# Recurrence steps in a staggered order over three engines, Fourier output kept by residue class, another order of opening and norms

## What was changed

Each step of ScalarE now begins with the `raw` chunk of two steps on and the gelu of the step before; gelu is computed for one chunk in every step instead of two chunks in four of the steps. `xf` blocks 4 to 7, `stage1`, `fold` and `stage2` are spread over steps 0 to 4 between the gates. ScalarE takes over the PSUM copies of `stage1`, `fold` and half of `stage2`, and the edge and pad scalings. VectorE works a step as close of the step before, input 0, squares 0 and 1, input 1, products and scans. The Fourier output `ft` is stored with the 64 tokens of a residue class (token modulo 32) next to each other, so the `stage2` copies write contiguous runs, and `merge_b` reads its moving operand with a step of 64 elements of 2 bytes. The first two sums of squares of layer 0 are done by matmuls with a matrix of ones, chunk by chunk. The weights of `xf` for layer 0 are loaded later. The norm ahead of the feed-forward part is placed one output chunk earlier, and the first two input blocks of that part are worked by bank, so that their first bank needs only the first 512 tokens. `merge_a` waits for each closed chunk by itself, `ffn_out` for each product by itself.

```diff
-GELU_AT = {1: [0, 1], 2: [2, 3], 4: [4, 5], 5: [6, 7]}
+FILL_A = {0: [("xf", 4), ("xf", 5)], 1: [("xf", 6), ("xf", 7)], 2: [("s1", 0), ("s1", 1)], 3: [("fold", 0), ("fold", 1)],
+          4: [("s2", 0, 0), ("s2", 0, 1)]}
+FILL_B = {2: [("s1", s_) for s_ in range(2, 8)], 3: [("fold", 2), ("fold", 3)],
+          4: [("s2", g_, f_) for g_ in range(1, 4) for f_ in range(2)]}
+
+
+def on_act(f):
+
+    return f[0] in ("s1", "fold") or (f[0] == "s2" and f[2] == 0)
 
...
 
+    def stat_first(pr):
+
+        ps = take("all", K.act, "ln", 0, 0, pr)
+        for m in range(8):
+            pe.wait_ge(K.act, "sq0", pr, m)
+            for qq in range(2):
+                ins = pe.e.matmul(ps[qq], lhsT=K.onesb[:], rhs=K.sqb[m % 2][:, qq * QW:(qq + 1) * QW], start=m == 0, stop=m == 7)
+            ins.then_inc(K.mm.sem, K.mm.tick("sq0", pr, m))
+        K.mm.also("stat", 0, 0, pr)
...
 
     def merge_a(l, m, p):
         s = K.slot_of(l, "merge", m)
-        pe.wait_ge(K.vec, "close", l, 7)
         ps = take("all", K.vec, "ma", l, m, p)
         for qq in range(2):
             q = 2 * p + qq
             for k in range(8):
+                pe.wait_ge(K.vec, "close", l, k)
                 ins = pe.e.matmul(ps[qq], lhsT=K.slot3[s][:, k, :], rhs=K.rg[:, k, q * QW:(q + 1) * QW], start=k == 0, stop=k == 7)
         ins.then_inc(K.mm.sem, K.mm.tick("ma", l, m, p))
 
...
+    def ffn_in_first(l, hf):
+
+        ps = {}
+        for qq in range(2):
+            pe.wait_ge(K.act, "h", l, 1, 2 * hf + qq, 7)
+            for j in range(2):
+                s = K.slot_of(l, "in", hf, j)
+                pe.wait_ge(K.ld[s], l, "in", hf, j)
+                for w in range(2):
+                    if qq == 0:
+                        ps[j, w] = take("all", *((K.act, "silu") if w == 0 else (K.vec, "uv")), l, hf, j)
+                    for k in range(8):
+                        ins = pe.e.matmul(ps[j, w][qq], lhsT=K.slot2[s][:, w, k, :], rhs=K.hq(k, 2 * hf + qq), start=k == 0, stop=k == 7)
+                    if qq == 1:
+                        ins.then_inc(K.mm.sem, K.mm.tick(("fu", "fv")[w], l, hf, j))
...
+        if l == 0:
+            stat_first(1)
         raw(l, 0, 0, "all")
-        stat(l, 0, 1)
+        raw(l, 1, 0, "all")
+        if l > 0:
+            stat(l, 0, 1)
...
         raw(l, 0, 1, "all")
-        xf(l, 4)
-        conv(l, 0, 0, "all")
-        conv(l, 0, 1, "all")
-        raw(l, 1, 0, "all")
         raw(l, 1, 1, "all")
-        xf(l, 5)
-        conv(l, 1, 0, "all")
-        conv(l, 1, 1, "all")
-        xf(l, 6)
-        raw(l, 2, 0, "all")
-        raw(l, 2, 1, "all")
-        xf(l, 7)
+        for c in range(2):
+            for p in range(2):
+                conv(l, c, p, "all")
+        for p in range(2):
+            raw(l, 2, p, "gate")
         for i in range(8):
             for d in range(2):
                 for p in range(2):
                     gate(l, i, d, 0, p)
-                    if i == 0:
-                        stage1(l, d * 2 + p)
             if i + 2 < 8:
                 for p in range(2):
                     conv(l, i + 2, p, "gate")
-            g = [(c, p) for c in GELU_AT.get(i, []) for p in range(2)]
-            for c, p in g[:2]:
-                gelu(l, c, p)
+            for f in FILL_A.get(i, []):
+                fills[f[0]](l, *f[1:])
             for d in range(2):
                 for p in range(2):
                     gate(l, i, d, 1, p)
-                    if i == 0:
-                        stage1(l, 4 + d * 2 + p)
-            if i == 1:
-                for rc in range(4):
-                    fold(l, rc)
-            for c, p in g[2:]:
-                gelu(l, c, p)
-            if i == 3:
-                for jg in range(4):
-                    for fp in range(2):
-                        stage2(l, jg, fp)
+            for f in FILL_B.get(i, []):
+                fills[f[0]](l, *f[1:])
             if i + 3 < 8:
                 for p in range(2):
                     raw(l, i + 3, p, "gate")
+            for p in range(2):
+                gelu(l, i, p)
...
+                if j == 0 and hf == 0:
+                    ffn_in_first(l, hf)
+                    K.mm.also("ring", l, "in", hf, 0)
+                elif j > 1 or hf > 0:
+                    ffn_in(l, hf, j)
...
+    def square_first(pr, m):
+        act.wait_ge(K.xin[pr][m], "x")
+        if m > 1 or pr > 0:
+            act.wait_ge(K.mm, "sq0", *((pr, m - 2) if m > 1 else (0, m + 6)))
+        act.e.activation(out=K.sqb[m % 2][:], in_=K.x(pr)[:, m, :], func=AF.Square).then_inc(K.act.sem, K.act.tick("sq0", pr, m))
+
...
             act.wait_ge(K.mm, "s2", l, 3, 1)
         act.e.activation(out=halves(K.rg[:, c, p * PW:(p + 1) * PW]), in_=K.pair("gelu", l, c, p), func=AF.Gelu_apprx_tanh, bias=K.plv(l, P_BIN + 8 + c)).then_inc(K.act.sem, K.act.tick("gelu", l, c, p))
 
+    def stage1(l, s):
+        act.wait_ge(K.mm, "s1", l, s)
+        if s >= 2:
+            act.wait_ge(K.s1w[s % 2], l, s - 2)
+        act.e.activation(out=K.s1t[s % 2][:], in_=K.pair("s1", l, s), func=AF.Identity).then_inc(K.act.sem, K.act.tick("s1", l, s))
+
+    def fold(l, rc):
+        act.wait_ge(K.mm, "fold", l, rc)
+        act.e.activation(out=halves(K.wff[:, rc, :]), in_=K.pair("fold", l, rc), func=AF.Identity).then_inc(K.act.sem, K.act.tick("fold", l, rc))
+
+    def stage2(l, jg, fp):
+        act.wait_ge(K.mm, "s2", l, jg, fp)
+        f = K.ft[:, 2 * fp:2 * fp + 2, :].rearrange("p f (r m) -> p f r m", r=32)
+        ps = K.pair("s2", l, jg, fp).rearrange("p f (r m) -> p f r m", m=64)
+        j0 = 4 * jg
...
-    for m in range(8):
-        square(0, -1, 1, m)
+        if n % 2 == 1:
+            square_first(1, n // 2)
     for l in range(L):
-        raw(l, 0, 0)
-        ln_exp(l, 0, 1)
+        if l == 0:
+            ln_exp(0, 0, 1)
+            raw(l, 0, 0)
+            raw(l, 1, 0)
+        else:
+            raw(l, 0, 0)
+            ln_exp(l, 0, 1)
+            raw(l, 1, 0)
...
+        for c in range(2):
+            raw(l, c, 1)
+        for c in range(2):
+            for p in range(2):
+                conv(l, c, p)
         for i in range(8):
-            g = [(c, p) for c in GELU_AT.get(i, []) for p in range(2)]
-            act.table(SET_GELU if g else SET_EXP)
+            act.table(SET_GELU)
+            if i + 2 < 8:
+                for p in range(2):
+                    raw(l, i + 2, p)
+            if i > 0:
+                for p in range(2):
+                    gelu(l, i - 1, p)
             for d in range(2):
                 for p in range(2):
                     tanh(l, i, d, 0, p)
             if i + 2 < 8:
                 for p in range(2):
                     conv(l, i + 2, p)
-            for c, p in g[:2]:
-                gelu(l, c, p)
+            for f in FILL_A.get(i, []):
+                if on_act(f):
+                    fills[f[0]](l, *f[1:])
             for d in range(2):
                 for p in range(2):
                     tanh(l, i, d, 1, p)
-            for c, p in g[2:]:
-                gelu(l, c, p)
+            for f in FILL_B.get(i, []):
+                if on_act(f):
+                    fills[f[0]](l, *f[1:])
             act.table(SET_EXP)
             for d in range(2):
                 kk = K.derv(l, D_KKH + d * 8 + i)
                 act.wait_ge(K.act, "tanh", l, i, d, 0, 1)
                 act.wait_ge(K.vec, "der", l)
                 act.e.activation(out=K.a(i, d)[:], in_=K.a(i, d)[:], func=AF.Exp, bias=kk, scale=kk).then_inc(K.act.sem, K.act.tick("exp", l, i, d))
-            if i + 3 < 8:
-                for p in range(2):
-                    raw(l, i + 3, p)
             act.table(SET_SQRT)
             for d in range(2):
                 act.wait_ge(K.vec, "asq", l, i, d)
                 act.e.activation(out=K.om(i, d)[:], in_=K.om(i, d)[:], func=AF.Sqrt, bias=K.q25t, scale=-0.25).then_inc(K.act.sem, K.act.tick("sqrt", l, i, d))
-        act.table(SET_EXP)
+                edge = K.a(i, d)[:].rearrange("p (s t) -> p s t", s=8)
+                edge = edge[:, 1:8, 0] if d == 0 else edge[:, 0:7, SEGW - 1]
+                act.e.activation(out=edge, in_=edge, func=AF.Identity, scale=K.misct[:, 0:1]).then_inc(K.act.sem, K.act.tick("edge", l, i, d))
+        act.table(SET_GELU)
+        for p in range(2):
+            gelu(l, 7, p)
...
+                square(l, 0, p, m)
+                if p == 1 and m == 0:
                     ln_exp(l, 1, 0)
-                if p == 1 and m >= 2:
-                    for n in range((m - 2) * 3, min((m - 1) * 3, 16)):
+                if p == 1 and m >= 1:
+                    for n in range((m - 1) * 3, min(m * 3, 16)):
                         apply(l, 1, 0, n)
...
-            dve.wait_ge(K.vec, "asq", l, i, d)
-            edge = a[:].rearrange("p (s t) -> p s t", s=8)
-            edge = edge[:, 1:8, 0] if d == 0 else edge[:, 0:7, SEGW - 1]
-            off = (M_FWD, M_BWD)[d]
```

(150 more changed lines are left out.)

60 lines of the change are left out of this document (16 added, 44 removed).

## What the kernel has to compute

```python
def block(x, mod, h0_f, h0_b, on_grid, ...):          # DEPTH = 4 layers, D_MODEL = D_RNN = 1024
    shift1, scale1, gate1, shift2, scale2, gate2 = mod
    h = rmsnorm(x, norm1_g) * (1.0 + scale1) + shift1
    z = h @ w_in + b_in                                # split into x_r, y_r, x_f, g_a, g_b
    x_r = depthwise_conv(x_r, conv_w, conv_b)
    rec, hf_last, hb_first = rglru_bidir(x_r, ...)
    out_a = (rec * jax.nn.gelu(y_r)) @ w_lru_out
    out_b = fourier_mix(x_f, on_grid) @ w_fnet_out
    x = x + gate1 * ((g_a * out_a + g_b * out_b) @ w_out)
    h2 = rmsnorm(x, norm2_g) * (1.0 + scale2) + shift2
    u, v = split(h2 @ ffn_w_in)                        # D_FF = 2816
    return x + gate2 * ((silu(u) * v) @ ffn_w_out), hf_last, hb_first

def rglru_direction(x, wa, ba, wx, bx, lam, h0, reverse):
    r = sigmoid(x @ wa + ba); i = sigmoid(x @ wx + bx) # per head of 256 channels
    log_a = -8.0 * r * softplus(-lam)
    a = exp(log_a)
    b = sqrt(-expm1(2.0 * log_a)) * (i * x)            # h0 enters at the first position
    return associative_scan(a, b)                      # h[t] = a[t] * h[t-1] + b[t]
```

## Where the time went without the edit

| | before |
|---|---|
| time, median of 3 runs | 4831.67 us |
| lowest, highest | 4679.72, 5181.88 us |
| time of the profiled execution | 4693.54 us |
| its span | 4692.5 us (cores 4660.6 to 4692.5) |
| granted clock of TensorE, mean by core | 0.928 to 0.933 |
| TensorE, VectorE, ScalarE, GpSimd busy | 84%, 45%, 34%, 6% |
| share of the chain that ended last | PE 68%, DVE 14%, ACT 8%, issue 6%, DMA 3% |
| ScalarE exponential, root, table load | 2.09, 2.00, 1.28 us each |
| VectorE pass over 2048 columns | 2.29 us each |
| 32 matmuls of 512 columns at full clock, merge | 6.91 us |

### One profiled run, no edit

The page is one execution under the profiler, slowest core; times in us unless marked ns, Lnnn a source line. Parts: engine busy times, 40 slices in busy tenths (PEclk is TensorE's granted clock), DMA queues, the critical chain, the costliest instruction groups (busy, mean ns, idle before and its releaser), DMA issues.

```text
span 4692.5 us, 47928 instructions; the slowest of 8 cores (4660.6 to 4692.5 us)
## 1 busy us (share of the span) xinstructions
PE 3945.1 (84%) x18832; PEld 1777.8 (38%) x19196; DVE 2116.7 (45%) x1796; ACT 1591.4 (34%) x1439; POOL 265.3 (6%) x509
## 2 busy tenths in 40 slices
PE   1866798999986689899998659989998766989997
PEld 0322344444432234444443224444443332434443
DVE  3577525222358843412135883432224777352222
ACT  3556214212255712412125561231214654132111
POOL 0000000001000000000100000000000000000000
PEclk9978899999997899999997879999999887999998
DMA  7121445669421133567832213356772212144463
GB/s 158 38 47 28 82 71 112 112 120 155 93 52 30 29 70 72 86 111 124 149 62 50 36 29 68 78 96 110 140 137 64 41 32 59 30 87 76 75 114 82
DMA packets 126412, 376.06 MB, mean 80 GB/s; under 512 B 21488, under 2 KB 41968, under 8 KB 125168
## 3 DMA queue, kind: packets, MB, share of 16 engines
q0 software_dynamic: 72000, 264.27, 35.4%
q1 hardware_dynamic: 54192, 108.70, 7.9%
HBM read 594.95 MB, written 42.21 MB: 136 GB/s over the span
## 4 chain that ended last, share of the span: by engine, by line
PE 68%; DVE 14%; ACT 8%; issue 6%; DMA 3%; SPq 0%; DVEq 0%; ACTq 0%; POOL 0%; POOLq 0%
PE ps_all L489 24%; PE ps_all L499 13%; PE ps_all L446 8%; PE ps_all L466 5%; PE ps_all L437 5%; PE ps_all L381 3%; PE ps_all L353 2%; PE ps_all L365 2%; PE ps_all L456 2%; DVE rb L960 2%; DVE x L987 2%; DMA slot_o<-wi 2%; PE ps_all L393 2%; ACT rb L746 2%; DVE rb L955 1%
## 5 line engine op out<-in xcount | busy, mean ns | idle before, releaser
L489 PE MATMUL ps_all<-h,slot_o 128*128 128x512 bf16 x5504 | 1222.1, 381 | 75.2 <-ACT h L620 54.7
L489 PEld LDWEIGHTS ps_all<-h,slot_o 128*128 128x128 bf16 x5632 | 548.3, 98 | 728.6 <-issue 81.7
L381 PE MATMUL ps_all<-conv,lru 128*128 128x512 bf16 x888 | 268.0, 444 | 290.6 <-ACT rb L664 274.9
L499 PE MATMUL ps_all<-uv,slot_d 128*128 128x512 bf16 x2004 | 459.4, 379 | 15.5 <-DVE uvx L1064 13.2
L1064 DVE TENSOR_TENSOR uv<-silu,ps_all 128x1024 bf16<-128x1024 f32 x128 | 156.3, 1221 | 675.4 <-PE ps_all L489 624.9
L446 PE MATMUL ps_all<-h,slot_a 128*128 128x512 bf16 x2006 | 448.4, 379 | 3.3 <-ACT rb L664 1.0
L692 ACT ACTIVATE silu<-ps_all 128x1024 f32<-128x1024 f32 x176 | 180.3, 1024 | 688.8 <-PE ps_all L489 688.6
L636 ACT ACTIVATE sq<-x 128x1024 f32<-128x1024 f32 x126 | 133.1, 1056 | 613.0 <-DVE x L987 583.1
L664 ACT ACTIVATE rb<-ps_all,der 128x1024 f32<-128x1024 f32 x256 | 277.1, 1112 | 87.9 <-PE ps_all L381 70.0
L499 PEld LDWEIGHTS ps_all<-uv,slot_d 128*128 128x128 bf16 x2048 | 199.8, 98 | 256.7 <-issue 16.9
L466 PE MATMUL ps_all<-rg,slot_a 128*128 128x512 bf16 x1001 | 238.0, 389 | 66.6 <-DVE rg L927 65.4
(11 more groups left out here) (113 smaller groups left out, 3999.2 us busy)
## 6 DMA issues: line engine op xcount, KB each, us to landing
slot_o<-wi POOLq DMA_DIRECT2D x176, 512.0 KB, 7.0
slot_a<-wa POOLq DMA_DIRECT2D x62, 768.0 KB, 10.4
slot_d<-wd POOLq DMA_DIRECT2D x64, 704.0 KB, 8.1
slot_a<-wm POOLq DMA_DIRECT2D x32, 768.0 KB, 9.0
xs<-x SPq DMA_DIRECT2D x48, 512.0 KB, 9.3
x<-xs SPq DMA_DIRECT2D x48, 512.0 KB, 12.6
x<-xT SPq DMA_DIRECT2D x32, 512.0 KB, 27.7
slot_o<-wo POOLq DMA_DIRECT2D x32, 512.0 KB, 9.9
```

Of the source, the lines that this page charges most:

```text
L381: ins = pe.e.matmul(ps[qq], lhsT=wt[:, d, w, kc, :], rhs=K.conv[i // 2 % 2][:, kc, q * QW:(q + 1) * QW], start=kc == 0, stop=kc == 1)
L489: ins = pe.e.matmul(ps[qq], lhsT=K.slot2[s][:, w, k, :], rhs=K.hq(k, 2 * hf + qq), start=k == 0, stop=k == 7)
L499: ins = pe.e.matmul(ps[qq], lhsT=K.slotd[s][:, j, :], rhs=K.uvt(j)[:, qq * QW:(qq + 1) * QW], start=j == 0, stop=j == NJ - 1)
```

## Measured

Change in run time: +2.0%.

| | before | after |
|---|---|---|
| median of the runs beside each other | 4755.69 us (4 runs) | 4967.38 us (4 runs) |
| lowest | 4676.36 us | 4770.36 us |
| profiled execution | 4693.54 us | 4770.75 us |
| ratio, after to before | | 1.0198, 95% interval 1.0154 to 1.0242 |

The kernel became about 2% slower: the interval lies above 1 as a whole and on both sides of 1.02.

The account below looks back on a forecast made before the run. TensorE was taken to set the pace outside the recurrence, engines waiting for each other inside it. 4692 - 280 (recurrence and opening, four layers) - 15 (squares) - 20 (norms) + 50 (strided read) gave about 4430 us, range 4300 to 4640.

Parts of the forecast that it names:

- What the strided read costs: Fourier merge on TensorE: reading with gaps of 128 bytes adds 0.1 us to each of 128 matmuls a layer, 50 in all.
- The named way to the other side: Fourier merge: strided reads cost TensorE a factor of four, 83 us a layer, time about 4710 us; within 2% had 0.09.
- Recurrence 50 us a layer shorter: Recurrence stage: overlapped chunks and packed Fourier copies bring 320 us down to 270, eight steps being 225 us.
- Opening 20 us a layer: Opening of each layer: four xf blocks, 28 us of critical TensorE time, leave it; the norm chain stays; 20 us gained.
- first squares 15 us: First norm chain: opening squares summed on TensorE remove most of the alternation of squares and adds, say 15 us.
- Norm ahead of the feed-forward part, 5 us a layer: Start of the feed-forward part: earlier norms give 5 us a layer, 20 in all.
- The sum without the read: Whole kernel: 4692 us less 280 for recurrence and opening, 15 for squares and 20 for norms, without the read's 50.

## Review

### Why the prediction was wrong

The forecast was 4430 us, with a chance of 0.87 for faster; the time was 4770 us, about 2% slower (ratio 1.0198, interval 1.0154 to 1.0242). The main cause is one term: the changed kernel reads the Fourier output for its merge matmuls with a step of 64 elements of 2 bytes, and each of these 512 matmuls takes 0.858 us in place of 0.216. With that read alone made contiguous, the cores of the changed kernel that had a granted clock of 0.964 to 0.969 took 4330.7 to 4354.0 us. With the old layout put back and all the rest of the change kept, it took 4401 us, ratio 0.942 to the kernel before. The kernel before with the new layout alone took 5016 us, ratio 1.074.

- **What the strided read costs (the step that failed).** The forecast put 0.1 us extra on each of 128 matmuls a layer, 50 us in all, with nothing behind the size. Measured: 0.642 extra each, 82 us a layer, and about 24 more because the granted clock of TensorE falls and the 256 matmuls a layer over the scan output, which alternate with the Fourier groups, run partly at half rate; together 106.4 a layer (the merge of the second layer took 301.5 us, and 195.1 with the contiguous read), 426 in all. The term was too small by a factor of eight and more.
- **The named way to the other side.** It said that strided reads could cost a factor of four, as strided writes cost VectorE (2.58 us against 0.68), and gave 4710 us. That was what happened, and the factor was right. The 60 us missing from it are the clock, about 4 x 24 = 96, less some 32 that the rest gained beyond the forecast (4345 us with the contiguous read against 4377 by the other terms). The only price of a strided access that the profile held pointed this way. By 4710 us the kernels would have been within 2% of each other, for which the forecast gave 0.09; for slower it gave 0.04. The error of judgement was there: a factor of four measured on one engine was taken as unlikely on another, with no row for it.
- **Recurrence 50 us a layer shorter.** Right. From the first gate to the last closed chunk the second layer took 344.4 us before and 295.3 after, 49 less. The forecast asked 28 us of VectorE for a step: in the changed kernel five of the seven steps from one closed chunk to the next took 28.0 to 29.5 us, and the two around `stage1`, `fold` and `stage2` 41.5 and 52.0; before, only two took 28 and four took 41 to 65. With the scattered copies put back and the new order kept, the last chunk closed 308.1 us behind the first gate, so about 36 of the 49 us are the order and 13 the copies.
- **Opening 20 us a layer, first squares 15 us.** Near. The second layer's opening shrank from 65.9 to 50.1 us, 16; in layer 0 the first gate came at 137.4 us in place of 173.3, 36 earlier, which is these 16 and 20 more. How much of the 20 is the squares was not measured apart.
- **Norm ahead of the feed-forward part, 5 us a layer.** Too low a gain, for it was 10: from the first output-projection matmul to the first feed-forward one 59.4 us in place of 69.7.
- **The sum without the read.** The terms gave 4692 - 315 = 4377 us; with the contiguous read it was about 4345. Some 16 of these 32 us are only the start: the forecast started from the 4692 us of the profiled execution, and the kernel before took 4676 at its lowest. Apart from one operand the plan paid.

It is shown, by changing only that, that the read costs the time. That the step and not the number of rows decides is shown too: with a step of 32 bytes 8 matmuls took 7.34 us in one long row and 7.34 in 16 rows, and with 16 short runs of neighbours 1.73. The fall of the clock is seen with the slow reads and is gone without them (0.85 over the merge against 0.99), but why it falls while TensorE stays busy is not shown.

### What to carry to other kernels

A layout that makes a copy cheap moves the scattered access to whoever reads it. Count both sides: here 18 copies a layer of up to 512 columns were made cheaper and 128 matmuls of 512 columns dearer, on the engine that sets the end. Before a matmul is given a step in its moving operand, time that one form alone; at a step of 4 bf16 elements its time doubles here, from 8 elements on it is about fourfold. And a TensorE that is 91% busy, with no idle time in its merge, is not proof of full speed: compare microseconds per matmul of equal shape along the chain.

### What the runs showed of the hardware

- A moving operand in bf16 ran 512 columns in 0.216 us with neighbours and in 0.226, 0.451, 0.676, 0.90 and 0.92 us at steps of 4, 8, 12, 16 and 32 bytes, and 0.857 at 64 and 128 bytes (each an eighth of 1.73, 1.81, 3.61, 5.41, 7.20, 7.34, 6.85 and 6.86 us). Runs of 32 neighbours with 64-byte gaps between them cost nothing.
- The granted clock fell without an idle TensorE: 0.61 over the 16 matmuls behind a group of slow reads at a step of 128 bytes, 1.00 in the gates behind those. After steps of 4 and 8 bytes those 16 matmuls still took 3.45 us; after 12 bytes they took 4.71.
- ScalarE pays for scattered 2-byte writes (64 bytes apart) as VectorE does: 2492 ns against 596 for 512 columns, and 2480 against 691.
